# Softmax mixer: query blocks from last to first, and the causal mask added on VectorE

**Profiler page.** How to read it: one execution, slowest core, us unless ns; L and a number is a source line. 1 busy time by engine, 2 the same in 40 slices (tenths; PEclk the granted TensorE clock), 3 DMA queues, 4 the chain that set the end, 5 groups by cost and what they waited for, 6 DMA issues and landing times.

```text
span 1635.8 us, 21111 instructions
## 1 busy us (share of the span) xinstructions
PE 1588.1 (97%) x7800; PEld 1325.1 (81%) x7800; DVE 1150.4 (70%) x1724; ACT 744.0 (45%) x1162; POOL 694.2 (42%) x487
## 2 busy tenths in 40 slices
PE   6999999999999999999999989999999999999996
PEld 4888888888888887888887868888888888888886
DVE  8558878437767668656336879986666579857977
ACT  3245454327888774511233644445444553433342
POOL 5222221522333145564443597765566323223334
PEclk9999999999999999999999999999999999999999
DMA  8211110101010143521333435554444598867672
GB/s 295 77 42 38 27 39 27 39 29 38 27 53 27 39 117 97 147 78 52 122 120 118 164 126 183 182 195 143 159 168 152 185 330 254 272 199 238 194 204 104
DMA packets 220693, 208.51 MB, mean 127 GB/s; under 512 B 9000, under 2 KB 190504, under 8 KB 218544
## 3 DMA queue, kind: packets, MB, share of 16 engines
q1 hardware_dynamic: 217424, 196.09, 38.7%
q10 hardware_dynamic: 3168, 11.08, 1.7%
HBM read 160.96 MB, written 46.17 MB: 127 GB/s over the span
## 4 chain that ended last, share of the span: by engine, by line
PE 83%; DVE 5%; ACT 4%; DMA 2%; POOL 2%; issue 2%; SPq 0%; DVEq 0%; ACTq 0%; POOLq 0%
PE dense L969 7%; PE dense L971 7%; PE dense L973 7%; PE dense L979 4%; PE dense L1315 3%; PE dense L1317 3%; PE dense L1316 3%; PE dense L1395 3%; PE dense L1396 3%; PE dense L1397 3%; PE mixA L1106 2%; PE dense L1047 2%; PE dense L1049 2%; PE dense L1048 2%; PE mixA L1315 2%
## 5 line engine op out<-in xcount | busy, mean ns | idle before, releaser
L969 PE MATMUL dense<-parts 128*128 128x512 f32 x528 | 183.3, 409 | 1.6 <-DVE page L2090 0.9
L943 POOL TENSOR_TENSOR parts<-page,parts 128x512 fp32r<-128x512 f32 x52 | 88.9, 1733 | 208.1 <-ACT parts L1909 208.1
L862 POOL TENSOR_TENSOR parts<-page,parts 128x512 fp32r<-128x512 f32 x108 | 156.3, 1469 | 44.9 <-ACT parts L1788 41.6
L971 PE MATMUL dense<-parts 128*128 128x512 f32 x528 | 174.0, 391 | 0.0
L973 PE MATMUL dense<-parts 128*128 128x512 f32 x528 | 173.3, 390 | 0.0
L854 POOL CAST parts<-page 128x1024 fp32r<-128x1024 f32 x43 | 49.3, 1145 | 287.4 <-PE dense L973 192.4
L905 POOL TENSOR_TENSOR page<-page 128x512 f32<-128x512 f32 x80 | 122.6, 1532 | 59.8 <-PE dense L1317 25.2
L913 POOL TENSOR_TENSOR parts<-page,parts 128x512 fp32r<-128x512 f32 x80 | 114.8, 1437 | 55.4 <-ACT parts L1835 50.6
L1919 ACT CAST parts<-page 128x1024 fp32r<-128x1024 f32 x56 | 58.8, 1055 | 142.8 <-DVE page L2614 123.2
L973 PEld LDWEIGHTS dense<-parts 128*128 128x128 f32 x528 | 99.1, 188 | 21.8
L971 PEld LDWEIGHTS dense<-parts 128*128 128x128 f32 x528 | 99.1, 188 | 21.0
(11 more groups left out here) (298 smaller groups left out, 4315.8 us busy)
## 6 DMA issues: line engine op xcount, KB each, us to landing
page<-in_w_ff SPq DMA_DIRECT2D x104, 512.0 KB, 6.0
page<-in_w_in SPq DMA_DIRECT2D x120, 256.0 KB, 3.2
page<-act_scratch SPq DMA_DIRECT2D x56, 512.0 KB, 5.7
act_scratch<-page SPq DMA_DIRECT2D x16, 1024.0 KB, 3.9
act_scratch<-page SPq DMA_DIRECT2D x16, 768.0 KB, 7.0
page<-in_w_o SPq DMA_DIRECT2D x32, 256.0 KB, 3.1
h_scratch<-page ACTq DMA_DIRECT2D x8, 512.0 KB, 3.5
page<-c_scratch SPq DMA_DIRECT2D x8, 512.0 KB, 5.0
```

The costliest lines, as they stand in the source:

```text
L862: ins = nc.gpsimd.tensor_tensor(R(lo, at, HALF), F(raw_page(c), at, HALF), R(hi, at, HALF).bitcast(F32), ALU.subtract)
L969: mm(o, whi, x_, start=first, stop=False)
L971: mm(o, whi, x_, start=False, stop=False)
```

**Starting point.**

| what | before |
|---|---|
| measured time, median of 3 | 1638.04 us |
| the profiled execution's own time | 1637.65 us |
| its span | 1635.8 us |
| TensorE matmul busy | 1588.1 us (97%) |
| TensorE weight loads busy | 1325.1 us (81%) |
| VectorE busy | 1150.4 us (70%) |
| ScalarE busy | 744.0 us (45%) |
| GpSimd busy | 694.2 us (42%) |
| chain that ended last, by engine | PE 83%, DVE 5%, ACT 4% |

**Reference program.**

```python
def fox_branch(q_lin, k_lin, v_lin, f_lin, f_bias):
    ...
    log_f = jax.nn.log_sigmoid(f_lin.astype(jnp.float32) + f_bias.astype(jnp.float32))
    c = jnp.cumsum(log_f.transpose(0, 2, 1), axis=-1)
    scale = FOX_HDIM ** -0.5
    for blk in range(S // FOX_BLOCK):
        start, end = blk * FOX_BLOCK, (blk + 1) * FOX_BLOCK
        qb = q[:, :, start:end]
        kb, vb = k[:, :, :end], v[:, :, :end]
        logits = jnp.einsum('bhqd,bhkd->bhqk', qb, kb).astype(jnp.float32) * scale
        logits = logits + (c[:, :, start:end, None] - c[:, :, None, :end])
        ...
        mask = k_pos[None, :] <= q_pos[:, None]
        probs = jax.nn.softmax(jnp.where(mask, logits, -jnp.inf), axis=-1)
        outs.append(jnp.einsum('bhqk,bhkd->bhqd', probs.astype(vb.dtype), vb))
```

**Patch.** Block order within a head becomes 7, 6, ..., 0 in place of 0, 1, ..., 7. The product of the identity and the causal square, which ended each score group on TensorE, is gone; VectorE adds the square (0 or -1e30) in place to the decay row's own 128 columns, one step ahead. ScalarE's exception for steps with G % 8 = 7, where the rounding of the weights came before the division, is gone too. Two helper functions of the same name were renamed, which changes nothing.

```diff
+def block_of(G):
+    return 7 - G % 8
 def turn_pieces(G):
-    return [(0, 4), (4, G % 8 + 1)] if G % 8 >= 5 else [(0, G % 8 + 1)]
+    i = block_of(G)
+    return [(0, 4), (4, i + 1)] if i >= 5 else [(0, i + 1)]
...
             def scores(G):
-                hh, i = G // 8, G % 8
+                hh, i = G // 8, block_of(G)
...
-                    last = L <= at + HALF
                     mm(mixA[:, cols], R(PG_QS[e], i * P, P), R(PG_KS[e])[:, cols], start=True, stop=False)
-                    mm(mixA[:, cols], R(PG_QS[e], i * P, P), R(PG_KL[e])[:, cols], start=False, stop=not last)
-                mm(mixA[:, L - P:L], identb[:, :], causal[:, :], start=False, stop=True,
-                   ).then_inc(qk_done, 1)
+                    ins = mm(mixA[:, cols], R(PG_QS[e], i * P, P), R(PG_KL[e])[:, cols], start=False, stop=True)
+                ins.then_inc(qk_done, 1)
...
             def weigh_values(m):
-                hh, last = m // 4, 2 * (m % 4) + 1
+                hh, last = m // 4, 7 - 2 * (m % 4)
...
                     A(x_, x_, ACT.Exp, bias=nmx[:, g % 2, :], accum_out=psm[:, g % 4, :]).then_inc(p_ready, 1)
                 if G and G % 8 == 0 and G <= 64:
                     stream_out(G // 8 - 1)
-                if 2 <= G < 66 and G % 8 == 7:
-                    high_parts(G)
                 if 1 <= G < 65:
                     divide(G)
-                if 2 <= G < 66 and G % 8 != 7:
+                if 2 <= G < 66:
                     high_parts(G)
...
+            def mask_diagonal(G):
+                hh = G // 8
+                if G % 8 == 0:
+                    dve.wait_ge(negc_in[hh % 2], 16 * (hh // 2 + 1))
+                if G == 0:
+                    dve.wait_ge(c_ready, 1)
+                square = F(PG_NEGC[hh % 2], block_of(G) * P, P)
+                then(V.tensor_tensor(square, square, causal[:, :], ALU.add))
+
+            mask_diagonal(0)
             for G in range(16 * NPAIR + 4):
...
                     V.tensor_tensor(yb, o_bank(m)[own, :], yb, ALU.add).then_inc(o_ready, 1)
+                if G < 63:
+                    mask_diagonal(G + 1)
                 if G >= 8 and G % 8 in (1, 2) and G // 8 + 1 < NFX:
                     hh = G // 8 + 1
```

More of the change, by code:

```diff
@@ L287, in block_kernel @@
         mean_w = sb("mean_w", [P, P], F32)
-        identb = sb("identb", [P, P], BF16)
         causal = sb("causal", [P, P], BF16)
@@ L468, in pt_part @@
         def pt_part(G, lo, at=0, to=None):
-            i = G % 8
+            i = block_of(G)
             v = R(PG_PTL2 if lo else PG_PTH2, 0, 2048).rearrange("q (j n) -> q j n", n=2 * P)
@@ L600, in load_gate, with gate_block @@
                     sp.wait_ge(pv_done, 8 * NPAIR)
-                def block_of(m, k):
+                def gate_block(m, k):
                     at = C_GA + P * GPAIRS[d][m - 1]
@@ L608, in load_gate @@
                         sp.wait_ge(g_split, AFTER_LEVELS + GAT[3, d] + 1)
-                    sp.dma_start(as4(gate_sum(d)), block_of(2, 1)).then_inc(gw_in[d], 16)
+                    sp.dma_start(as4(gate_sum(d)), gate_block(2, 1)).then_inc(gw_in[d], 16)
                 m, k = {1: (1, 1), 2: (1, 2), 5: (2, 2), 6: (1, 1), 3: (1, 2), 7: (1, 1), 4: (2, 2)}[i]
-                sp.dma_start(as4(F(GSLOT[d], HALF, HALF)), block_of(m, k)).then_inc(gw_in[d], 16)
+                sp.dma_start(as4(F(GSLOT[d], HALF, HALF)), gate_block(m, k)).then_inc(gw_in[d], 16)
             sp.dma_start(F(PG_X), x_t[0]).then_inc(x_in[0], 16)
@@ L682, in store_hidden, with ff2_block @@
                 sp.dma_start(act_scratch[j, :, 3 * HALF:], F(PG_TO[q % 2], 0, 4 * HALF)).then_inc(act_stored[q % 2], 16)
-            def block_of(h, d, m, k):
+            def ff2_block(h, d, m, k):
                 at = 256 * d + P * (m - 1)
@@ L696, in load_fw @@
                         sp.wait_ge(f_split, w - 8 + 1)
-                    sp.dma_start(F(PG_RS + d).rearrange("q (j n) -> q j n", j=8), block_of(h, d, 2, 1)).then_inc(fr_in[d], 16)
+                    sp.dma_start(F(PG_RS + d).rearrange("q (j n) -> q j n", j=8), ff2_block(h, d, 2, 1)).then_inc(fr_in[d], 16)
                 m, k = {1: (1, 1), 5: (2, 2), 6: (1, 1), 3: (1, 2), 2: (1, 2), 7: (1, 1), 4: (2, 2)}[i]
-                sp.dma_start(F(FW_SLOT[w % 6][1]).rearrange("q (j n) -> q j n", j=8), block_of(h, d, m, k),
+                sp.dma_start(F(FW_SLOT[w % 6][1]).rearrange("q (j n) -> q j n", j=8), ff2_block(h, d, m, k),
                              ).then_inc(fw_in[w % 6], 16)
@@ L1640, in divide @@
                 g = G - 1
-                x_ = F(score_page(g), 0, (g % 8 + 1) * P)
+                x_ = F(score_page(g), 0, (block_of(g) + 1) * P)
                 act.wait_ge(rinv_ready, g + 1)
@@ L1673, in _ @@
                     act.wait_ge(pv_done, m + 1)
-                    nc.scalar.copy(F(PG_YB[m // 8], (m % 4) * 2 * P, 2 * P)[own, :], o_bank(m)[other, :]).then_inc(o_moved, 1)
+                    nc.scalar.copy(F(PG_YB[m // 8], (3 - m % 4) * 2 * P, 2 * P)[own, :], o_bank(m)[other, :]).then_inc(o_moved, 1)
                 if G >= 8 and G % 8 == 1 and G // 8 + 1 < NFX:
@@ L2065, in _ @@
                 dve.wait_ge(h_stored[i], 16 * (TT // 2))
-            dve.wait_ge(ident_in, 16)
             dve.wait_ge(consts_in, 32)
-            V.tensor_copy(identb[:, :], ident[:, :])
             V.tensor_copy(causal[:, :], F(PG_T3, 0, P))
@@ L2265, in _ @@
                 if G < 64:
-                    hh, L = G // 8, (G % 8 + 1) * P
+                    hh, L = G // 8, (block_of(G) + 1) * P
                     dve.wait_ge(qk_done, G + 1)
[L2268 to L2271, removed]
                     if G >= 3:
@@ L2283, in _ @@
                     g = G - 2
-                    L = (g % 8 + 1) * P
                     if g >= 2:
@@ L2287, in _ @@
                     if g % 2 == 0:
-                        V.memset(blocks[:, g % 8 + 1::16, 0:P].bitcast(F32), 0.0)
+                        V.memset(blocks[:, block_of(g)::16, 0:P].bitcast(F32), 0.0)
                     for p, (at, to) in enumerate(turn_pieces(g)):
@@ L2295, in _ @@
                     own = qk_rows(m // 4 % 2)[0]
-                    yb = F(PG_YB[m // 8], (m % 4) * 2 * P, 2 * P)[own, :]
+                    yb = F(PG_YB[m // 8], (3 - m % 4) * 2 * P, 2 * P)[own, :]
                     dve.wait_ge(o_moved, m + 1)
                     V.tensor_tensor(yb, o_bank(m)[own, :], yb, ALU.add).then_inc(o_ready, 1)
+                if G < 63:
+                    mask_diagonal(G + 1)
                 if G >= 8 and G % 8 in (1, 2) and G // 8 + 1 < NFX:
```

**Predicted.** The prediction took TensorE, busy 24.54 of 25 us in the softmax mixer, as the bound, so shed work comes off the end and waits are added: 1638.04 - 8.5 + 8 = 1637.5 us, range 1628 to 1647.

**After the run.** New time over old: 1.0105, so slower.

The changed kernel takes 1653.78 us (median of 4 runs, 1652.04 to 1656.43), the kernel before 1637.36 us beside it: ratio 1.0105, 95% interval 1.0093 to 1.0117. It is 16.4 us slower.

The account below looks back on a forecast made before the run.

Parts of the forecast that it names:

- 5.5 us of mask products: TensorE in the softmax mixer: dropping 64 mask products at 0.07 to 0.10 us each takes 4.5 to 6.4 us off the end.
- 2 us of old waits: TensorE in the mixer: the waits that the old block order itself causes, about 2 us, go away.
- 1 us of idle at the end: TensorE while the last head drains: about 1 us of idle goes, because its last blocks are now small.
- 8 us of new waits: TensorE before the product with blocks 7 and 6: 1.2 us in six heads, 1 us in the first, added.
- the chain: Block 7's exponential to block 6's rounding, about 10 us, then VectorE's subtraction; TensorE arrives about 9.5 us after that exponential can start.
- the strongest way to the other side: Adds and next head's key copy on VectorE delay reciprocals: 2.2 us wait per head, 1647 us; slower by over 0.2%: 0.34.

**Why the prediction was wrong.**

The forecast was 1637.5 us in a range of 1628 to 1647 us: 8.5 us shed (5.5 us of mask products, 2 us of old waits, 1 us of idle at the end) against 8 us of new waits. The kernel took 1653.78 us against 1637.36 us. Three steps failed: the products were counted as time off the end, the new waits were sized at less than half, and the adds on VectorE were priced at nothing.

**The main cause is the order of the blocks.** With the order reversed and the mask left on TensorE the kernel takes 1648.78 us, 11.3 us more than before (ratio 1.0066, 1.0051 to 1.0081). The adds on VectorE account for most of the other 5 us: taking them out of the changed kernel gives 1649.26 us, 4.5 us less. Dropping ScalarE's exception (rounding ahead of the division in steps with G % 8 = 7) in the old order gives 1637.22 us against 1637.69 us, nothing; keeping it in the new order was not tried.

**How the order costs time.** Block 7 has 1024 keys, block 0 has 128, and TensorE multiplies two finished blocks at a time by the values. In every step but the exception ScalarE does the exponential and the division of a new block before it rounds the weights of the one before. In the old order the last wide block of a head is followed by a narrow one of the next: from the exponential of block 7 to the last rounding needed for the product with blocks 6 and 7, ScalarE takes 6.57 us. In the new order blocks 6 and 5 follow, and the same stretch takes 11.07 us. TensorE reaches the product earlier than that and its weight load stands idle for 1.61 or 1.75 us in six of the eight heads, and again for 0.72 to 1.09 us at the product with blocks 5 and 4. That ScalarE's list sets the first wait was shown by one swap: with block 6 rounded before block 5 is divided the changed kernel takes 1647.76 us, 6.0 us less, and the first waits of the eight heads fall from 12.8 to 6.8 us. The rounding of the next head's queries (1.04 us) stands in this stretch too, but not in the first and the last head, whose first waits are still 1.20 and 1.49 us; it is a small part at most.

**The step that sized the waits was right in kind and too small.** The prediction named the chain (about 10 us of ScalarE's work, then VectorE's subtraction, against 9.5 us of TensorE's own) and forecast a wait of 1.2 us in six heads and 1 us in the first, 8 us in all. In one head the chain on ScalarE was 11.07 us: the operations that the prediction listed were priced nearly right, but the three waits for reciprocals between them took 1.07 us, and the sum left only a few tenths for them. VectorE's subtraction ended 0.88 us after the rounding, and TensorE stood ready 10.4 us after the exponential began. The first waits of the eight heads add up to 12.8 us. The second wait of each head was not in the sum at all: 6.8 us more. With one late wait of 0.54 us that is 20.2 us on the weight-load side, where the old order had 5.4 us. With the order alone changed the first waits add up to 9.2 us, near the forecast's 8, and the second to 4.3 us. With the mask gone from TensorE as well, and no adds, they are 12.4 and 5.4 us: the shorter TensorE's list, the longer it waits, which the sum didn't allow for.

**The step that counted the mask products as 5.5 us off the end failed.** A busy share of 98% on TensorE (24.54 of 25 us) was read as "what is shed comes off the end". It does not in the new order: with the blocks reversed, the kernel takes 1648.78 us with the 64 products and 1649.26 us with no mask, and the waits before the products with the values grow from 14.0 to 18.3 us. In the old order, moving the mask to VectorE gave 1637.83 us against 1637.45 us (ratio 0.9991 to 1.0009), and that wait grew from 5.4 to 13.1 us; here adds came as products went, so it doesn't price the products alone. The trace of the kernel before already showed the sign: ahead of two of the four products of a head, in seven of the eight heads, the weight loads wait 0.24 to 0.33 us for VectorE's subtraction, so there was little or no slack there, and time taken off TensorE's side turns into idle time.

**The adds were not off the path.** Priced at 0.3 us each, with room on VectorE, they were left out of the sum and stood only in the strongest way to the other side. They stand in VectorE's list just ahead of the reciprocal that ScalarE's division needs; ScalarE waits 34.5 us for reciprocals in the changed kernel, 21.7 us without the adds and 14.8 us before. The adds barely touch the first wait, which is 1.61 or 1.75 us in the same six heads without them too; of their 4.5 us, 1.9 us show before the products with the values (18.3 us without the adds, 20.2 us with them) and 2.0 us at the weight loads of the scores (5.9 and 7.9 us). And 15 of the 64 took 0.41 to 1.16 us in place of 0.27 to 0.29, which makes 25.5 us of adds. The prediction's strongest rival (adds and the key copy hold back the reciprocals, 2.2 us of waits a head) came nearest in size, 2.5 us a head, but not in cause: without any add the waits are still 18.3 of the 20.2 us. Its time, 1647 us, was too low because it still took the 8.5 us of gains off.

**What was right:** the chain and the place of the first wait, and the 1 us that would come back at the end, where the last blocks are narrow. From the last scores to a point in the projections behind the mixer, as windows, before and in the changed kernel:

```profile
562.10:580.00 17.90, 16.75 (x96) 13.87 (x96) 9.94 (x18) 10.48 (x19) 3.84 (x3) 1.00 0.34 89
581.10:595.30 14.20, 14.09 (x72) 11.54 (x71) 7.53 (x17) 7.84 (x17) 3.84 (x3) 1.00 0.43 113
```

TensorE's idle time there fell from 1.15 to 0.11 us. From the first to the last scores (361.85 to 581.1 us, before 362.30 to 562.1) the mixer is 19.4 us longer and the whole span only 15.3; most of this difference of 4.1 us is no gain, since the wide last blocks' transposes and products, which came behind the last scores before, now stand ahead of them. How much of the order's 11.3 us each of the two waits makes was not separated by a run either; moving 1.3 us of TensorE's dense work ahead of the first wait took 4.4 us off (1649.39 us) and opened a third wait of about 0.5 us, without a fall of the summed weight-load waits (21.2 us), so where that gain comes from stays open too.

**What to carry to other kernels.**

An engine that is 98% busy is not the limit in every step: look at the points where it picks up the other engines' results, and count as the gain of shortening its list only the time by which those results are there before it. In a software pipeline with fixed lists, the size of the next block decides how long the last one waits for its finishing step, so putting the widest blocks side by side can cost time though no work is added. Before moving a small operation to an engine "with room", check what stands right behind it in that engine's list, and which other engine is at work at that moment: here 15 of 64 adds took 0.41 to 1.16 us in place of 0.28 us.

**What the runs showed of the hardware.**

VectorE's add of two operands in SBUF, when it starts during a subtraction on GpSimd, does not end before that subtraction has. GpSimd's subtractions on the timeline of the changed kernel (L814 is four in a row, 1.30 us each; L867 two):

```profile
484.38 5.20 POOL L814 TENSOR_TENSOR parts<-page,parts 64x512 fp32r<-64x512 f32 x4 [19.12 <-DVE parts L2309]
...
490.76 2.60 POOL L867 TENSOR_TENSOR parts<-page,parts 128x512 fp32r<-128x512 f32 x2
```

and VectorE at the same time, the output add (one operand in PSUM), the mask add, and the reciprocal behind it:

```profile
487.18 0.43 DVE L2302 TENSOR_TENSOR page<-dense,page 64x256 f32<-64x256 f32 x1
487.64 0.79 DVE L2264 TENSOR_TENSOR page<-page,causal 128x128 f32<-128x128 f32 x1
488.46 0.16 DVE L2273 RECIPROCAL rinv<-psm 128x1 f32<-128x1 f32 x1
```

The third subtraction ends at 484.38 + 3 x 1.30 = 488.28 us, and the add at 488.43 us, 0.15 us later. The add at 491.45 us took 0.75 us and ended at 492.20 us; the first subtraction of the pair ended at 490.76 + 1.30 = 492.06 us, 0.14 us earlier. Of the 15 long adds, 14 began while such a subtraction ran and one while GpSimd copied and rounded; the output add with an operand in PSUM kept its 0.43 us. One mask add began 0.01 us before a subtraction, at 363.28 us, and took its usual 0.28 us. The Trainium skill, page "SBUF — State Buffer", section "SBUF: two separate sides", says that the port pair VectorE shares with GpSimd "is an **exclusive lock**, not a bandwidth split", taken also by a VectorE operation with two SBUF inputs against a GpSimd operation that reads SBUF. The trace agrees: the adds resume with the end of the GpSimd instruction, not at a lower rate. It did not settle the outcome, since all adds together cost 4.5 us, but it puts 0.3 to 0.6 us in front of most of the reciprocals concerned, about two in a head.
